# A new order of the first projection group, and the masks of attention group A added by VectorE

## Chip, cores and metric

One Trainium2 chip, all 8 of its cores. The time is the device time in microseconds of the slowest core, taken for the whole kernel (one launch).

## The reference

One step of a one-layer encoder over two requests: a prompt of 1024 rows, of which each core owns 128 and needs the keys and values of all, and a sample of 16 new rows a core with a cache. Model width 1024, four attention groups of four heads of 64:

```
xn = rmsnorm(x) * g_attn
q, k, v of groups A, B, C, D (and forget gates of D) = xn @ w_in
A  stick-breaking: z = q k / 8, mask k_pos < q_pos
   log_keep = where(mask, -softplus(z), 0); after = reversed cumsum(log_keep) - log_keep
   w = where(mask, exp(log_sigmoid(z) + after), 0); out = w v
B  sliding window with sinks; C  differential attention; D  attention with forget gates
h = x + concat(A, B, C, D) @ w_out
h = h + relu(rmsnorm(h) @ w_up)^2 @ w_down
h = h + sigmoid(h @ w_ple_gate) * (p @ w_ple_proj);  y = rmsnorm(h)
```

The new keys, values and log gates are outputs too.

## The kernel before

Every core does the same program. Its own 128 prompt rows are placed last (columns 896 to 1023 of the turned x, `OWN0` on), the 16 sample rows behind them, so `TOK` is 1040 columns; slots that lie in the future are masked. x comes turned, in four chunks of 260 columns (1040 KB each). ScalarE scales each chunk and rounds it to `x_hi`, VectorE subtracts to `x_lo` (step XS, two halves of a chunk each). A product of keys or values is then three matmuls in the type f32r (hi x hi, hi x lo, lo x hi; `three`, L1099), 8 blocks of the width 1024: 24 matmuls a tile. A value tile (step V, `values`) has 128 tokens as the stationary operand and 256 value columns moving; a key tile (step K, `keys`) has 128 key features stationary and 260 tokens moving. Query tiles (step Q) are plain f32, each operation two passes, 16 matmuls of 144 columns. Tiles go through two banks of PSUM in turn; a tile waits until the one two places before it is emptied.

The weights come as tiles of 512 KB through a ring of 4, issued by SP; values' and keys' weights are split into hi (ScalarE) and lo (VectorE) by step W. SP issues everything in one written order: first value tile weights, chunk 0 in two halves around the second, chunks 1 to 3, x rows 0 to 3, constants, then the first key weights, rows 4 to 8 (each when its slot is free), and the rest.

Group A is projected before the norm is known: its keys, values and queries are scaled afterwards. The x rows (512 KB each, four slots in the tile `work`) are squared and summed (step SQ: even ones by ScalarE, odd ones squared by GpSimd and summed by VectorE), step R makes 1/rms, and RT turns it by PE into rows. Then VectorE scales the keys (L849) and queries (L853), GpSimd the values (L549). `flat` (L308) lays the four chunks of x over tiles that are free at that time; chunk 2 lies in the keys of group A, chunks 0 and 3 and chunk 1 in keys and values of group C.

The order of all steps is one list, made by `schedule`; each engine runs through it and does its part of each step, in this order. Group A's projection runs alone (nine value tiles, then the four key tiles of block 0, the two query tiles, the four key tiles of block 1); then the projection of C is merged with the attention of A, that of D with C, that of B with D and B. A tick is one projected tile. A's scores for heads 0 and 1 stand behind the first value tile of C.

Attention of A, for each head (1024 keys): PE computes the scores of two heads (L1249) and adds the masks by multiplying with the identity (L1261, L1262, 512 columns each, f32r); ScalarE takes Abs, Exp, Ln (L740 to L744) from the scores; VectorE max-and-add (L973), the reversed running sum (L978) and the subtraction (L980); ScalarE the last Exp (L809); PE turns the weights (L1276) and weighs the values (L1294). Group D adds its gate sums by two matmuls a head (L1259) and the mask of the second half of the columns by another (L1262), for which GpSimd changes the last 128 columns of the mask after A. Group B needs its values and keys of the last tiles only; its value tiles 6 to 8 compute all 256 columns of the weights tile, whose first half are the key weights.

Behind the attention come the output projection (L1652) and the MLP and gate (L1631), 144 columns a matmul.

Of the kernel before, what the change touches and what calls it, by code (L numbers as in the profile page):

```python
# [39 lines left out]
P = 128  # L40
D = 1024
# [124 lines left out]
def schedule():  # L166
    def project(g):
# [60 lines left out]
def encoder(nc, i, o):  # L228
    with ExitStack() as ctx:
# [56 lines left out]
        with ExitStack() as mem, ExitStack() as early:  # L286
# [21 lines left out]
            flat = [KT[1][:, :, :].rearrange("p a n -> p (a n)"), V[1][:, :, :].rearrange("p a n -> p (a n)")[:, 0:KD * CH], KT[0][:, :, :].rearrange("p a n -> p (a n)")]  # L308
# [49 lines left out]
            x_in, x_rest = [sem(f"x_chunk_in{c}") for c in range(4)], sem("x_first_chunk_second_half_in")  # L358
# [15 lines left out]
            a_abs, a_exp, a_ln, a_sp, a_sum = (sem("stick_" + n) for n in ("abs", "exp", "ln", "softplus", "summed"))  # L374
# [7 lines left out]
            mask_set = sem("own_mask_changed")  # L382
# [110 lines left out]
            def keys_scaled(eng, g, j=0):  # L493

                evacuated(eng, first_key(g, j))
                if g == "A" and j == 0:
                    eng.wait_ge(k_scaled, 1)
# [3 lines left out]
            def pool_steps(pool, steps):  # L501
# [40 lines left out]
                def store_values(g):  # L542
                    x, at = BUF[g], (P if g == "B" else 0)
                    evacuated(pool, ("V", g, 8))
                    if g == "A":
                        pool.wait_ge(n_col, 1)
                        v, rest = V[x][:, 0:SLOTS, :], V[x][0:DEC_S, SLOTS, :]
                        nc.gpsimd.tensor_tensor(rest, rest, rcol[0:DEC_S, SLOTS:].broadcast_to((DEC_S, 2 * P)), ALU.mult).then_inc(v_scaled, 1)
                        nc.gpsimd.tensor_tensor(v, v, rcol[:, 0:SLOTS].unsqueeze(2).broadcast_to((P, SLOTS, 2 * P)), ALU.mult).then_inc(v_scaled, 1)  # L549
                        pool.wait_ge(v_scaled, 2)  # L550
# [20 lines left out]
                def finish_bias(g):  # L571
                    pool.wait_ge(bias_in[g], 80)
                    if g == "B":
                        pool.wait_ge(f_slots, 3)
# [29 lines left out]
                def change_mask():  # L604

                    pool.wait_ge(s_full, SCORES["A", SAMPLE - 1, 0] + 1)
                    pool.wait_ge(mask_in, 64)
                    nc.gpsimd.tensor_copy(mask[:, 3 * P:], own_masks[:, 1, :]).then_inc(mask_set, 1)

# [11 lines left out]
                for step in steps:  # L621
# [7 lines left out]
                    elif kind == "RT":  # L629
                        store_values("A")  # L630
                        new_keys("A", 0)
                    elif kind == "K" and step == first_key(step[1], step[2]) and step != first_key("A", 0):
# [11 lines left out]
                    elif kind == "FT":  # L644
# [3 lines left out]
                        for n in (1, 2):  # L648
                            pool.wait_ge(f_slots, n)
                            nc.gpsimd.tensor_scalar(fcum[n][64:65, :], slots[64:65, 0:fcum[n].shape[-1]], 0.0, None, ALU.mult).then_inc(f_slots, 1)  # L650
# [1134 lines left out]
```

## Time and profile before

| | us |
|---|---|
| median of 3 runs | 437.49 |
| all runs | 437.08, 437.49, 439.67 |
| the profiled execution, its own time | 438.66 |
| its span on the slowest core (4) | 436.8 |
| shortest span of a core (3) | 429.7 |
| PE busy, core 4 | 417.3 |
| VectorE busy | 168.7 |
| ScalarE busy | 125.7 |
| GpSimd busy | 60.1 |

The time of an execution is longer than the span, which runs from the first to the last instruction of a core. The span is cut into engines' busy time; matmuls overlap, so PE's busy time tells where PE had work, and the distance from one matmul's start to the next tells the price of one.

### The profile page before, as it was taken

The page shows a single profiled execution, that of the slowest core. Times are in us where ns is not written, and L with a number is a line of the kernel's source. Part 1 is how long each engine was busy: PE and PEld are TensorE (multiplying, and loading weights), DVE is VectorE, ACT ScalarE, POOL GpSimd, SP SyncE. Part 2 cuts the span into 40 slices and gives each one's busy share as a digit, 9 for nine tenths or more (in the row PEclk, how much of TensorE's full clock was granted, in tenths as well). Part 3 has the DMA queues.
Part 4 walks back from the last instruction along what each step waited for, and adds up shares of the span by engine and source line. Part 5 has one row for each costly group of instructions (what it writes and reads, how often), then busy time and mean ns, then how long its engine had stood idle before and what let it go on. Part 6 is the DMA issues. An engine that isn't in the chain of part 4 may idle for free.

```text
span 436.8 us, 8188 instructions; the slowest of 8 cores (429.7 to 436.8 us)
## 1 busy us (share of the span) xinstructions
PE 417.3 (96%) x3425; PEld 392.9 (90%) x3425; DVE 168.7 (39%) x352; ACT 125.7 (29%) x272; POOL 60.1 (14%) x77
## 2 busy tenths in 40 slices
PE   9899889699999999999999999999999999999992
PEld 8799889599899988889997778999999999999992
DVE  2665418364655348556434425441111100000035
ACT  2674303083731244415223435231111100000022
POOL 0004524400015100010064100000000000000032
PEclk9999989699999999999999999999999999999998
DMA  6992997411002501000540179887887837778501
GB/s 171 266 297 90 284 266 219 172 54 44 2 14 86 206 15 48 2 17 2 194 125 2 26 201 333 313 262 275 259 275 267 272 133 283 262 250 317 201 2 55
DMA packets 25925, 71.61 MB, mean 164 GB/s; under 512 B 3648, under 2 KB 9896, under 8 KB 25888
## 3 DMA queue, kind: packets, MB, share of 16 engines
q1 hardware_dynamic: 22528, 64.57, 44.9%
q0 software_dynamic: 2976, 6.22, 4.8%
q8 instruction: 28, 0.46, 0.5%
q10 hardware_dynamic: 384, 0.29, 0.2%
q14 instruction: 9, 0.07, 0.1%
HBM read 69.43 MB, written 3.32 MB: 167 GB/s over the span
## 4 chain that ended last, share of the span: by engine, by line
PE 79%; DMA 8%; DVE 5%; ACT 4%; SPq 2%; issue 1%; DVEq 0%; ACTq 0%
PE scores L1631 32%; PE projected L1100 9%; PE projected L1101 8%; PE projected L1102 8%; PE projected L1155 4%; PE scores L1249 4%; PE turned L1276 3%; DMA weight_ring<-w_k 3%; PE projected L1294 2%; DMA weight_ring<-w_q 2%; DMA keys_turned<-x_turned 2%; PE projected L1330 2%; PE scores L1652 2%; DVE keys_turned L849 1%; SPq L1455 1%; DMA work<-x_rows 1%
## 5 line engine op out<-in xcount | busy, mean ns | idle before, releaser
L1100 PE MATMUL projected<-w_values_hi,x_hi 128*128 128x256 f32 (+3 forms) x240 | 71.1, 296 | 6.4 <-DVE keys_turned L889 3.6
L1101 PE MATMUL projected<-w_values_lo,x_hi 128*128 128x256 f32 (+3 forms) x240 | 69.1, 288 | 0.0
L1102 PE MATMUL projected<-w_values_hi,x_lo 128*128 128x256 f32 (+3 forms) x240 | 69.1, 288 | 0.0
L1631 PE MATMUL scores<-h_times_gain,weight_ring 128*128 128x144 f32 x512 | 63.0, 286 | 0.0
L1631 PE MATMUL scores<-hidden,weight_ring 128*128 128x144 f32 x512 | 62.9, 286 | 0.0
L1631 PEld LDWEIGHTS scores<-h_times_gain,weight_ring 128*128 128x128 f32 x512 | 62.9, 190 | 0.0
L1631 PEld LDWEIGHTS scores<-hidden,weight_ring 128*128 128x128 f32 x512 | 62.8, 190 | 0.0
L1100 PE MATMUL projected<-x_hi,w_keys_hi 128*128 128x260 f32 x192 | 55.4, 289 | 0.1
L1102 PE MATMUL projected<-x_hi,w_keys_lo 128*128 128x260 f32 x192 | 54.2, 282 | 0.0
L1101 PE MATMUL projected<-x_lo,w_keys_hi 128*128 128x260 f32 x192 | 54.2, 282 | 0.0
L1100 PEld LDWEIGHTS projected<-w_values_hi,x_hi 128*128 128x128 f32 (+1 forms) x240 | 44.0, 183 | 10.6 <-issue 4.7
L1101 PEld LDWEIGHTS projected<-w_values_lo,x_hi 128*128 128x128 f32 (+1 forms) x240 | 44.1, 184 | 0.8
L1102 PEld LDWEIGHTS projected<-w_values_hi,x_lo 128*128 128x128 f32 (+1 forms) x240 | 44.1, 184 | 0.7
L1100 PEld LDWEIGHTS projected<-x_hi,w_keys_hi 128*128 128x128 f32 x192 | 36.1, 188 | 0.5 <-issue 0.2
L1101 PEld LDWEIGHTS projected<-x_lo,w_keys_hi 128*128 128x128 f32 x192 | 36.2, 188 | 0.0
L1102 PEld LDWEIGHTS projected<-x_hi,w_keys_lo 128*128 128x128 f32 x192 | 36.1, 188 | 0.0
L1505 POOL TENSOR_SCALAR x_own<-h_times_gain,gain_columns 128x144 f32<-128x144 f32 x8 | 5.5, 688 | 181.7 <-DVE h_times_gain L1600 181.7
L1589 DVE SCALAR_TENSOR_TENSOR hidden_relu<-scores,rms 128x144 f32<-128x144 f32 x32 | 9.7, 307 | 47.9 <-PE scores L1631 47.9
L1593 DVE TENSOR_TENSOR h_turned<-scores,h_turned 128x144 f32<-128x144 f32 x8 | 2.5, 308 | 60.3 <-PE scores L1631 60.3
L1530 ACT ACTIVATE hidden<-hidden_relu 128x144 f32<-128x144 f32 x32 | 10.1, 322 | 47.6 <-DVE hidden_relu L1589 47.6
L1533 ACT ACTIVATE x_own<-scores 128x144 f32<-128x144 f32 x8 | 2.3, 290 | 74.4 <-PE scores L1631 74.4
L1155 PE MATMUL projected<-x_own_normed,weight_ring 128*128 128x144 f32 x128 | 18.7, 307 | 3.3 <-DMA weight_ring<-w_q 3.3
(245 smaller groups left out, 582.8 us busy)
## 6 DMA issues: line engine op xcount, KB each, us to landing
weight_ring<-w_up SPq DMA_DIRECT2D x32, 512.0 KB, 4.9
weight_ring<-w_down SPq DMA_DIRECT2D x32, 512.0 KB, 4.7
weight_ring<-w_v SPq DMA_DIRECT2D x8, 512.0 KB, 5.2
work<-x_rows SPq DMA_DIRECT2D x8, 512.0 KB, 10.2
weight_ring<-w_q SPq DMA_DIRECT2D x8, 512.0 KB, 5.6
weight_ring<-w_out SPq DMA_DIRECT2D x8, 512.0 KB, 11.0
weight_ring<-w_ple_gate SPq DMA_DIRECT2D x8, 512.0 KB, 5.9
weight_ring<-w_k SPq DMA_DIRECT2D x6, 512.0 KB, 7.9
```

Of the source, the lines that this page charges most:

```text
L1100: nc.tensor.matmul(out, ah, bh, start=first, stop=False)
L1101: nc.tensor.matmul(out, ah, bl, start=False, stop=False)
L1102: return nc.tensor.matmul(out, al, bh, start=False, stop=last)
L1155: last = nc.tensor.matmul(bank(step)[:, 0:OWN], ring[:, t % RING, k * P:k * P + P], xown[:, k, :], start=k == 0, stop=k == KD - 1)
L1249: last = nc.tensor.matmul(scores_of(g, y, m)[:, cols], QT[x][rows, y // 2, 0:P], KT[x][rows, y // 2, cols], start=True, stop=g == "C", ski ...
L1276: last = nc.tensor.transpose(tb[0:hi - lo, y * P:(y + 1) * P], probs(g, u)[:, lo:hi], ident)
L1294: last = nc.tensor.matmul(bank(step)[HD * half:HD * half + HD, 0:P], V[x][:, SLOTS - nb + y, at:at + HD], PT[:, half, first:first + P], st ...
L1330: last = nc.tensor.matmul(bank(step)[:, 0:OWN], w[:, at:at + P], oT[:, k, :], start=n == 0, stop=n == 3)
L1530: nc.scalar.activation(hid[:, f, :], up[:, f % 4, :], ACT.Square).then_inc(hid_done, 1)
L1589: nc.vector.scalar_tensor_tensor(up[:, f % 4, :], product_bank(("up", f)), 0.0, r[:, 0, :], ALU.max, ALU.mult).then_inc(product_read(("up" ...
L1631: last = nc.tensor.matmul(product_bank(step), w[:, (k % KD) * P:(k % KD) * P + P], operand[:, k, :], start=k == 0, stop=k == blocks - 1)
L1652: last = nc.tensor.matmul(product_bank(step), w[:, at:at + P], oT[:, k, :], start=n == 0, stop=n == 3)
```

## The change

- Order of group A: values 0 and 1, key tile (0,0), values 2 and 3, key tile (0,1), values 4 and 5, key tile (0,2), values 6 to 8, key tile (0,3), both queries, then the key tiles of block 1. The first key weights are split directly behind the first value weights. A key tile of block 0 waits only for its own chunk of x.
- SP issues the first key weights before chunk 1 of x, chunk 1 in two halves, the second key weights before the x rows; x rows 0 to 3 and the constants wait until chunk 2 is split, since chunk 2 now lies in `work`; both query tiles are issued before rows 4 to 8.
- The scaling of A by 1/rms: keys and queries by VectorE as before, but in two steps (AS) behind key tiles (1,2) and (1,3); values by ScalarE, tile by tile, no longer by GpSimd.
- Masks of A's heads are no longer matmuls. VectorE adds the whole mask row block to the scores and writes the result to SBUF; the scores are free after that, and the later passes read the copy. The running sums overwrite their input.
- Group D: the slot mask of columns 512 to 895 goes into the row of the gate matmul, and the mask matmul is one of 128 columns; GpSimd's change of the mask is gone.
- Group B's value tiles multiply 128 columns instead of 256.

```diff
@@ schedule
-            out = [("TAB",), ("W", "v", g, 0), ("XS", 0, 0), ("W", "v", g, 1), ("XS", 0, 1), v[0], ("E", 0)]
-            out += [v[1], ("XS", 1, 0), ("XS", 1, 1), ("E", 1), v[2], ("XS", 2, 0), ("E", 2), ("XS", 2, 1), v[3], ("E", 3), ("XS", 3, 0)]
-            out += [v[4], ("E", 4), ("XS", 3, 1), v[5], ("E", 5), ("W", "k", g, 0), v[6], ("E", 6), v[7], ("SQ", 0), ("SQ", 1), ("E", 7), v[8], ("SQ", 2), ("SQ", 3), ("E", 8)]
-            squares = [[("SQ", 4)], [("SQ", 5)], [("SQ", 6), ("SQ", 7)], []]
-            for n, item in enumerate(k[0]):
-                out += [item] + squares[n]
-            out += [("W", "k", g, 1)] + q + [k[1][0], ("SQ", 8), ("R",), ("W", "v", nxt, 0), k[1][1], ("W", "v", nxt, 1), ("RT",)]
-            return out + k[1][2:]
+            def v_out(*ts):
+                return [s for t in ts for s in (v[t], ("E", t))]
+            out = [("TAB",), ("W", "v", g, 0), ("XS", 0, 0), ("W", "v", g, 1), ("XS", 0, 1), v[0], v[1], ("W", "k", g, 0), ("E", 0), ("E", 1)]
+            out += [("XS", 1, 0), k[0][0], ("XS", 1, 1), v[2], v[3], ("E", 2), ("E", 3), ("XS", 2, 0), k[0][1], ("XS", 2, 1)]
+            out += v_out(4) + [("XS", 3, 0), ("XS", 3, 1)] + v_out(5) + [k[0][2], ("SQ", 0), ("SQ", 1)]
+            out += v_out(6) + [("SQ", 2), ("SQ", 3)] + v_out(7, 8) + [("SQ", 4), k[0][3], ("SQ", 5), ("W", "k", g, 1), q[0], ("SQ", 6), q[1], ("SQ", 7)]
+            out += [k[1][0], ("SQ", 8), ("R",), ("W", "v", nxt, 0), k[1][1], ("W", "v", nxt, 1), ("RT",), k[1][2], ("AS", 0), k[1][3], ("AS", 1)]
+            return out
@@ chunks of x
-            flat = [..., ..., KT[0][:, :, :].rearrange("p a n -> p (a n)")]
+            flat = [..., ..., work[:, :, :].rearrange("p a n -> p (a n)")[:, 0:KD * CH]]
@@ ScalarE: values of A
+                def scale_first_values():
+                    act.wait_ge(n_col, 1)
+                    for t in range(SLOTS + 1):
+                        evacuated(act, ("V", "A", t))
+                        rows = P if t < SLOTS else DEC_S
+                        nc.scalar.mul(V[BUF["A"]][0:rows, t, :], V[BUF["A"]][0:rows, t, :], rcol[0:rows, t:t + 1]).then_inc(v_scaled, 1)
@@ VectorE: masks of A
+                    if g == "A" and u < SAMPLE:
+                        scores_full(dve, g, u)
+                        ...
+                        if u >= 2:
+                            dve.wait_ge(weights["A"], u - 1)
+                        nc.vector.tensor_tensor(second(g, u), scores_of(g, u), key_masks[:, :], ALU.add).then_inc(score_read_sem(g, u), 1)
@@ VectorE: sums
-                        nc.vector.tensor_tensor_scan(c[:, ::-1], b[:, ::-1], b[:, ::-1], 0.0, ALU.add, ALU.max).then_inc(a_sum, 1)
+                        nc.vector.tensor_tensor_scan(b[:, ::-1], b[:, ::-1], b[:, ::-1], 0.0, ALU.add, ALU.max).then_inc(a_sum, 1)
                         dve.wait_ge(a_sum, u + 1)
-                        nc.vector.tensor_tensor(c, z, c, ALU.subtract).then_inc(score_read_sem(g, u), 1)
+                        nc.vector.tensor_tensor(c, z, b, ALU.subtract).then_inc(a_left if u < SAMPLE else score_read_sem(g, u), 1)
@@ PE: values, keys
-                        last = three(bank(step)[0:hi - lo, 0:w], xh[:, k, lo:hi], xl[:, k, lo:hi], wvh[:, k, 0:w], wvl[:, k, 0:w], k == 0, k == KD - 1)
+                        last = three(bank(step)[0:hi - lo, at:w], xh[:, k, lo:hi], xl[:, k, lo:hi], wvh[:, k, at:w], wvl[:, k, at:w], k == 0, k == KD - 1)
-                    pe.wait_ge(x_lo, KD * 4)
+                    pe.wait_ge(x_lo, KD * (n + 1) if g == "A" and j == 0 else KD * 4)
@@ PE: scores of A and D
-                        else:
-                            nc.tensor.matmul(out[:, halves_of[0]], ident_r[:, :], slots[:, :], start=False, stop=True, skip_group_check=True)
-                        last = nc.tensor.matmul(out[:, halves_of[1]], ident_r[:, :], mask[:, :], start=False, stop=True, skip_group_check=True)
-                        last.then_inc(s_full, 1)
+                        nc.tensor.matmul(out[:, OWN0:SEQ], ident_r[:, :], own_masks[:, 1, :], start=False, stop=True, skip_group_check=True).then_inc(s_full, 1)
@@ SP
                             x_chunk(0, (4, KD))
-                            for c in range(1, 4):
+                        elif n == 2:
+                            x_chunk(1, (0, 4))
+                            x_chunk(1, (4, KD))
+                            for c in (2, 3):
                                 x_chunk(c, (0, KD))
+                        elif n == 3:
+                            sp.wait_ge(x_lo, KD * 3)
                             for t in range(4):
                                 x_rows(t)
                             ...
-                        elif n == 2:
+                        elif n == 5:
                             for t in range(4, SLOTS + 1):
                                 x_rows(t)
```

## Rows read from the trace of the kernel before

Times are microseconds from the start of the span of the core named; PE is the engine that multiplies, PEld its weight load, DVE VectorE, ACT ScalarE, POOL GpSimd, SP and the names ending in q the queues that issue DMAs.

**Rows 1.** First line of the page.

```profile
span 436.8 us, 8188 instructions; the slowest of 8 cores (429.7 to 436.8 us)
```

**Rows 2.** Timeline of PE: first scores on core 3, then on core 4 (start us, us).

```profile
78.04 1.99 PE L1249 MATMUL scores<-keys_turned,queries_turned 64*128 64x512 f32 x8
...
85.10 1.99 PE L1249 MATMUL scores<-keys_turned,queries_turned 64*128 64x512 f32 x8
```

**Rows 3.** Busy time by stretch, core 4; columns as in the first line.

```profile
core 4: us, PE busy (x) PEld busy (x) DVE busy (x) ACT busy (x) POOL busy (x), PEclk, DMA share, GB/s
...
18.10:23.50 5.40, 3.48 (x18) 3.51 (x18) 3.31 (x8) 3.59 (x9) 0.00 (x0) 0.69 0.85 256
...
53.00:62.30 9.30, 5.96 (x35) 5.89 (x35) 2.08 (x4) 2.10 (x3) 4.76 (x9) 0.82 0.98 249
...
70.00:79.72 9.72, 6.07 (x51) 5.84 (x50) 9.69 (x11) 0.00 (x0) 6.62 (x6) 0.92 0.75 195
...
79.72:85.20 5.48, 5.48 (x26) 5.29 (x26) 0.28 (x1) 0.00 (x0) 0.92 (x2) 0.52 0.49 192
...
94.00:130.00 36.00, 35.49 (x304) 32.41 (x305) 20.47 (x20) 17.17 (x26) 2.67 (x3) 1.00 0.06 20
...
286.00:428.00 142.00, 142.00 (x1160) 141.84 (x1158) 20.81 (x69) 15.71 (x49) 4.65 (x7) 1.00 0.67 231
```

**Rows 4.** Waits of PE, core 4 (total us, times, longest).

```profile
PE projected L1100 <- DVE keys_turned L889: 3.6, 1, 3.6
...
PE projected L1155 <- DMA weight_ring<-w_q: 3.3, 1, 3.3
...
PE projected L1100 <- issue: 1.9, 1, 1.9
```

**Rows 5.** Timeline of ScalarE, core 4: scaling of chunks 1 and 3.

```profile
18.89 3.33 ACT L671 ACTIVATE x_hi<-values,gain_columns 128x260 fp32r<-128x260 f32 x8 [1.78 <-DMA values<-x_turned]
...
28.20 1.73 ACT L671 ACTIVATE x_hi<-keys_turned,gain_columns 128x260 fp32r<-128x260 f32 x4 [0.34 <-DMA keys_turned<-x_turned]
```

**Rows 6.** Timeline of PE, core 4: 120 value matmuls lie between these two.

```profile
24.10 0.28 PE L1100 MATMUL projected<-w_values_hi,x_hi 128*128 128x256 f32 x1
...
38.24 0.28 PE L1100 MATMUL projected<-w_values_hi,x_hi 128*128 128x256 f32 x1
```

**Rows 7.** Timelines of VectorE, GpSimd and ScalarE, core 4: scaling, and x own.

```profile
32.86 1.36 DVE L828 TENSOR_TENSOR x_own_normed<-x_hi,x_lo 128x1152 f32<-128x1152 f32 x1
...
72.56 5.69 DVE L849 TENSOR_TENSOR keys_turned<-keys_turned,x_rstd 128x1040 f32<-128x1040 f32 x1
...
73.55 3.60 POOL L549 TENSOR_TENSOR values<-values,x_rstd_columns 128x2048 f32<-128x2048 f32 x1
...
85.21 0.47 ACT L720 ACTIVATE values<-projected,x_rstd_columns 128x256 f32<-128x256 f32 x1 [15.75 <-PE projected L1102]
```

**Rows 8.** Timelines of SP and GpSimd, core 4: row tiles 4 to 8, row tile 7.

```profile
39.66 6.33 SPq L1455 DMA_DIRECT2D work<-x_rows  x5
...
49.98 1.90 POOL L526 TENSOR_TENSOR work<-work 128x1024 f32<-128x1024 f32 x1 [1.43 <-DMA work<-x_rows]
```

**Rows 9.** Timeline of PE, core 4: masks of group A.

```profile
87.36 0.39 PE L1262 MATMUL scores<-key_masks,identity_rounded 128*128 128x512 f32 x1
...
87.82 0.39 PE L1262 MATMUL scores<-key_masks,identity_rounded 128*128 128x512 f32 x1
```

**Rows 10.** Timelines of ScalarE, PE and GpSimd, core 4: head 1, bias rows.

```profile
101.72 1.06 ACT L809 ACTIVATE work<-work 128x1024 f32<-128x1024 f32 x1 [3.60 <-DVE work L980]
...
103.98 1.03 PE L1276 MATMUL turned<-constants_in_sbuf,work 128*128 128x128 f32 x8
...
71.82 1.13 POOL L518 DMA_DIRECT2D bias_rows_repeated<-bias_rows  x1 [14.06 <-DMA bias_rows<-weights_turned]
```

**Rows 11.** Timeline of PE's weight loads, core 4.

```profile
192.47 0.30 PEld L1174 LDWEIGHTS projected<-gate_log_sums_before,ones 128*128 128x128 f32 x2 [0.17 <-issue]
...
192.68 0.30 PEld L1175 LDWEIGHTS projected<-gate_log_masked,constants_in_sbuf 128*128 128x128 f32 x2
```

**Rows 12.** DMA issues: KB, us from issue to landing.

```profile
key_masks<-slot_mask POOLq DMA_DIRECT2D x1, 256.0 KB, 11.0
```

More of the change, by code:

```diff
@@ L495, in keys_scaled @@
                 evacuated(eng, first_key(g, j))
-                if g == "A" and j == 0:
-                    eng.wait_ge(k_scaled, 1)
+                if g == "A":
+                    eng.wait_ge(k_scaled, j + 1)
             READY = 10
@@ L628, in pool_steps @@
                             table_store()
[L629 to L632, printed above, removed]
+                    elif kind == "AS":
+                        new_keys("A", step[1])
+                        if step[1] == 1:
+                            store_keys("A")
+                            store_values("A")
+                    elif kind == "K" and step[1] != "A" and step == first_key(step[1], step[2]):
                         new_keys(step[1], step[2])
@@ L666, in x_high @@
                 def x_high(c, half):
-                    act.wait_ge(x_rest if c == 0 and half else x_in[c], 16)
+                    act.wait_ge(x_rest[c] if c < 2 and half else x_in[c], 16)
                     if c == 0:
@@ L970, in attend_on @@
                     if g == "A":
-                        b, c, z = probs(g, u), second(g, u), scores_of(g, u)
+                        b, c = probs(g, u), second(g, u)
+                        z = c if u < SAMPLE else scores_of(g, u)
                         dve.wait_ge(a_ln, u + 1)
@@ L1248, in scores @@
                             rows = slice(first, first + HD // maps_of(g))
-                            last = nc.tensor.matmul(scores_of(g, y, m)[:, cols], QT[x][rows, y // 2, 0:P], KT[x][rows, y // 2, cols], start=True, stop=g == "C", skip_group_check=True)
-                            if g == "C" and cols.start:
+                            last = nc.tensor.matmul(scores_of(g, y, m)[:, cols], QT[x][rows, y // 2, 0:P], KT[x][rows, y // 2, cols], start=True, stop=g in "AC", skip_group_check=True)
+                            if g in "AC" and cols.start:
                                 last.then_inc(s_full, 1)
-                    if g == "C":
+                    if g in "AC":
                         return
@@ L1255, in scores @@
                         out = scores_of(g, y, m)
-                        if g == "D":
-                            for half, cols in enumerate(halves_of):
-                                nc.tensor.matmul(out[:, cols], picker[:, y:y + 1].broadcast_to((65, P)), fcum[half][0:65, :], start=False, stop=half == 0, skip_group_check=True)
-                        else:
-                            nc.tensor.matmul(out[:, halves_of[0]], ident_r[:, :], slots[:, :], start=False, stop=True, skip_group_check=True)
-                        last = nc.tensor.matmul(out[:, halves_of[1]], ident_r[:, :], mask[:, :], start=False, stop=True, skip_group_check=True)
-                        last.then_inc(s_full, 1)
+                        for half, cols in enumerate(halves_of):
+                            nc.tensor.matmul(out[:, cols], picker[:, y:y + 1].broadcast_to((65, P)), fcum[half][0:65, :], start=False, stop=half == 0, skip_group_check=True)
+                        nc.tensor.matmul(out[:, OWN0:SEQ], ident_r[:, :], own_masks[:, 1, :], start=False, stop=True, skip_group_check=True).then_inc(s_full, 1)
                 def turn_weights(step):
@@ L1341, in pe_steps @@
                         turn_rstd()
-                    elif step == ("V", "A", 0):
-                        first_values()
+                    elif kind == "V" and step[1] == "A" and step[2] < 4:
+                        if step[2] % 2 == 0:
+                            first_values(step[2])
                     elif kind == "V":
-                        if step != ("V", "A", 1):
-                            values(step)
+                        values(step)
                     elif kind == "K":
```

92 lines of the change are left out of this document (49 added, 43 removed).

## Prediction

> **What bounds the kernel now.** Begin with the cores: their spans go from 429.7 us (core 3) to 436.8 (core 4, whose profile is read here) [rows 1]. Then look for the place where they part. The first score matmul of group A starts at 78.04 us on core 3 and at 85.10 on core 4 [rows 2]: 7.06 apart, the whole difference in the spans. So everything behind the first scores takes the same time on a fast and on a slow core, and the first 85 us are what sets the slowest core. The table of stretches says why [rows 3]: from 94 to 130 us PE is busy 35.49 of 36.00, from 286 to 428 it is busy all the time (1160 matmuls of 144 columns in 142.00, 0.122 each). There only PE work that goes away counts. In the first 85 us PE is short of work three times: busy 3.48 of 5.40 at 18.1 to 23.5, 5.96 of 9.30 at 53.0 to 62.3, 6.07 of 9.72 at 70.0 to 79.7; and each time the granted clock falls (0.69, 0.82, then 0.52 at 79.72 to 85.20, where 26 matmuls take 5.48 us: mostly the 1.2 GHz level). The waits name the releasers [rows 4]: 1.9 us without one shown, which is the arrival of chunk 1 of x (its scaling starts at 18.89 [rows 5]); 3.3 for the first query weights; 3.6 for VectorE's scaling of the keys.
>
> How much is there? At full clock, 120 value matmuls lie between 24.10 and 38.24 [rows 6]: 0.118 each, so a tile of 24 costs 2.83. From 11.5 us (first value matmul) to 85.1 PE does 18 such tiles (9 values, 8 keys, 1 of group C), 32 query matmuls (32 x 0.122 = 3.9) and 18 small turning ones of 128 columns (2.1 at 0.12): 50.9 + 3.9 + 2.1 = 56.9 us of work in 73.6. So 16.7 us are idle or slow clock.
>
> **The new order of the first group.** I walk through it on core 4.
> Start: values 0 and 1 need chunk 0 and end at about 18.0, as now. Next stands key chunk 0, which needs the first key weights and chunk 0 of x only. That tile is now issued third, 512 KB ahead of chunk 1. x chunk 1 (1040 KB) arrives at 18.89 and chunk 3 at 28.20 after it [rows 5], two MB apart: some 4.5 us for 1 MB, so the key tile is in by about 16.2, and cast by ScalarE and split by VectorE, each about 1.2 us for 1024 columns (1.36 for 1152 [rows 7]), at about 18.6. Idle 0.6 instead of 1.9.
> Chunk 1 then arrives about 2.3 us later than now (21), in two halves, the first at 19; PE wants it at 21.4. Chunk 2 is wanted at 30 and in by 26, though VectorE does its second half only after it has emptied key tile 1 at 30.5: just in time. Chunk 3 (28.2 + 2.3, and its two passes wait behind E4) is wanted at 38.4 and split by 37.
> From 18.6 PE has 15 tiles of group A and one of C (16 x 2.83 = 45.3), the queries 3.9, the turns 2.1: 51.3, so scores at 69.9 if nothing is late.
> What can be late: x chunk 2 now lies in the tile that the x rows need, so SP holds the rows, and behind them the constants, both query tiles and rows 4 to 8, until chunk 2 is split, about 32; before, the rows went out right behind chunk 3. 2.1 MB of rows, 0.4 of constants and 1.0 of query weights at 4.5 us for 1 MB: the query weights land at 44 to 48; wanted at 49.8, 11 tiles after 18.6. That removes the 3.3 us wait. Rows 4 to 7 follow at 48 to 54. Before, the ones issued from 39.66 had row tile 7 in at 49.98 [rows 8]. On VectorE the reduction of tile 5 now stands ahead of the split of the second key weights: tile 5 in at 50, GpSimd's square 1.90, the reduction and the split 1.22 each: 54.3, then the first queries are emptied, and key tile (1,0) starts at 54.8 where PE wants it at 53.7. This is the tightest place. I take 1.1 us of wait here, and 1.5 us more for the slowest of the eight cores and for clock lost with it. Bounds: 0 (rows land at the pace of [rows 8]) to 7 (both the wait and a fallen clock at two places, as in [rows 3]).
> End: the key scaling. It takes 5.69 us for 1040 columns while GpSimd multiplies the values from 73.55 on (3.60); a multiplication of 1152 columns, also with both inputs in SBUF, took 1.36 [rows 7]. The values are now scaled by ScalarE, which waits 15.75 us before 85.21 (9 pieces at 0.47, 4.2 us, behind the first weights of C). So the scaling costs 1.25 + 0.5 for the queries: key tile (1,2) is emptied at 64.7, (1,3) at 67.6, and all is scaled at 68.3, before the scores of 69.9. Were 5.69 its own price, the scores would wait until about 72.3.
> The Trainium skill (SBUF — State Buffer, Who interferes with whom) says that a VectorE instruction with two SBUF inputs and a GpSimd instruction that reads SBUF exclude each other, the second waiting for the first. The 5.69 beside 1.36 agrees. By that rule the squares that stay on GpSimd can also hold back a split by 1.90, which would make the wait at key tile (1,0) up to 1.9 longer.
> Scores then start at 69.9 + 2.6 = 72.5 on the slowest core: 12.6 us earlier than 85.1.
>
> **Masks of group A on VectorE.** PE loses 8 matmuls of 512 columns at 0.23 (two lie between 87.36 and 87.82 [rows 9]): -1.9. They are on the path. VectorE gains 4 adds of 1024 columns at about 1.2; it is 20.47 of 36 us busy in that part [rows 3], so as work they hide. As latency they count: the scores are full 0.9 earlier, the add costs 1.2, hand-overs 0.4: ScalarE starts 0.7 later after the start of the scores. For head 1 the exp ended at 102.78 and PE turned it at 103.98 [rows 10]: 1.2 of slack, less 0.9 (PE is faster) less 0.7: PE waits 0.4. Bounds 0 to 1.5. Between scores and turning of heads 2 and 3 lie as many tiles and more small steps, so nothing is counted there. Sums in place save a buffer and no time; the scan stays the same instruction. Two more releases come near. The slot mask lands 11.0 us after its issue [rows 12]; GpSimd issues it behind its last square, now about 54, then about 58: 69, just before the scores. ScalarE's first pass waits for the bias rows, landed at 71.82 [rows 10] and then, 4 us later, at about 75.8, as it falls due.
>
> **Masks of group D.** Four matmuls go from 512 to 128 columns; the slot mask of the second half goes through the row that the gate matmul already reads, and GpSimd's chain there has one more tiny link, hidden with about 1 us of slack behind B's values. **Values of group B.** 72 matmuls go from 256 columns to 128. What does one of 128 cost? No row has this type at under 256 columns. The weight loads give a floor: four loads of 128 columns in a row, before matmuls of only 44 and 40 columns, start some 0.11 apart (two pairs 0.21 apart, 192.47 and 192.68) [rows 11]. So two tiles go from 0.118 to 0.110: 48 x 0.008 = 0.4. The third has 16 columns of weights and is free of that floor: at half the columns, 24 x 0.059 = 1.4. Together -1.8; ends -4.2 (half for all 72) and, if the short form took the double pass that plain f32 takes, 0.22 each: 72 x 0.10 = +7.2. D: 4 x (0.23 - 0.11) = -0.5; ends -0.7 and 0. I take -1.8 since the load rows are the nearest.
> The Trainium skill (TensorE: Matmul & The Clock Gate, Back-to-back issue gap) gives 81 ns for a 128-column matmul with its weight load in a stream. That would make the values 72 x 0.037 = 2.7 instead of 1.8 and the time 0.9 lower. The 0.11 of our rows is f32 weights, and it decides here.
>
> **Sum.** The profiled execution took 438.66 us, its span is 436.8, so 1.9 lie around it. -12.6 -1.9 +0.4 -0.5 -1.8 = -16.4: 422.3 for that execution. It was 1.2 above the median of 437.49; against the median the same sum gives 421.1.
>
> **The rivals.**
> A. Short f32r matmuls cost the double pass. For: nowhere in the trace is this type used with fewer than 256 columns, 144-column operands go in plain f32. Against: what the rows show of short matmuls, 0.11 apart at 40 columns, is explained by the weight loads alone [rows 11]. B's values +7.2 instead of -1.8, D 0 instead of -0.5: 421.1 + 9.5 = 430.6. Chance 0.15.
> B. The sums of squares take over as the bound: rows start on SP only at 32 us, in one queue, and PE waits at the queries, at key (1,0), or at the turn of the rstd. For: the DMA engines were full (share 0.98) from 53 to 62.3 [rows 3]. Against: the bytes are the same, and chunk 2 is split when the queue has just run dry. With 4 us more of waits and a half clock behind it (24 matmuls at 0.21 instead of 0.118, 2.3 us): 427. Chance 0.20, a quarter of that so late (9 us or more) that the time is within 1%.
> C. Slower than before: the same SP wait, but the slots of the rows decide. Each of rows 4 to 7 waits for a reduction that now stands behind a key or value tile in VectorE's order, so each round of row, square, reduction costs a PE tile and a DMA. It decides if the last sum is ready after 60 + 16 = 76 us; at 80 the time is 441. Against: the reductions stand three tiles apart at most, that is 8.5 us. Chance 0.03.
> The forecast has 0.60, and 0.02 is left for a still faster outcome.
>
> **Range and chances.** The forecast's own bounds: no stall at all 418.5, and B's values at half 416; with 5 us more of stalls 426. Rival B lies inside up to 427, rival A at 430.6. I reach from 416.5 to 431. A measurement of this kernel tells about 1% from nothing. Faster by over 1% (under 433.1): 0.60 + 0.15 + 0.15 + 0.02 = 0.92. Within 1%: 0.05. Slower: 0.03.
>
> **What will show it.** In the changed profile: the first score matmul at 70 to 75 us on every core, and the cores closer together; no wait for query weights; the 1040-column scaling at 1.3 us; clock near 1 from 11 to 85 us; a PE wait, if there is one, ahead of the second key block, released by VectorE's split; four adds of 1.2 in group A and no mask matmuls; turning of head 1 with a short wait on ScalarE; B's value matmuls 0.11 apart (0.22: rival A). From first scores to the end 351.7 now, about 348 then. Wrong if the first scores come after 80 us.

## The result, and the profile after

The changed kernel takes 431.67 us (median of 4 runs, 429.89 to 433.41), the kernel before 438.56 beside it (437.08 to 439.67): ratio 0.9858, 95% interval 0.9809 to 0.9907. A second chip gave 0.989 (0.9863 to 0.9917). It is faster, by 6.9 us where 16.4 were forecast, and its time is 0.7 us above the upper end of the range.

The spans and the mean clock of the cores:

```profile
core 0: 426.0 us, clock 0.989
...
core 3: 428.6 us, clock 0.984
core 4: 430.5 us, clock 0.984
core 5: 421.6 us, clock 0.992
```

Timeline of PE, the first scores on core 4 and on core 5:

```profile
78.81 0.70 PE L1271 MATMUL scores<-keys_turned,queries_turned 64*128 64x512 f32 x2
...
69.89 1.56 PE L1271 MATMUL scores<-keys_turned,queries_turned 64*128 64x512 f32 x6
```

As in [rows 1, 2] the cores part ahead of the first scores. Core 5 has them at 69.89, close to the sum without a stall (69.9); core 4 at 78.81 instead of 72.5. Subtract the first scores' start from the span: 430.5 - 78.81 = 351.7 is left on core 4, and the same on cores 3 and 5; 426.0 - 75.81 = 350.2 on core 0 and the other four. Before, it was 351.6 to 351.9; about 348 was forecast. So there are two misses: 6.3 us ahead of the scores on the slowest core, and 2.2 to 3.7 behind them.

Waits of PE on core 4 (total us, times, longest), which answer to [rows 4]:

```profile
PE projected L1122 <- DVE queries_turned L907: 5.4, 1, 5.4
PE projected L1122 <- ACT values L712: 2.6, 2, 2.2
```

The waits for the query weights (3.3) and for the key scaling (3.6) are gone; these two are there instead. Stretches of core 4, then the first two key tiles of block 1 on core 5, where PE hardly waited (0.4):

```profile
core 4: us, PE busy (x) PEld busy (x) DVE busy (x) ACT busy (x) POOL busy (x), PEclk, DMA share, GB/s
54.20:59.60 5.40, 0.00 (x0) 0.00 (x0) 3.77 (x4) 2.76 (x5) 4.82 (x5) 0.86 0.48 151
59.60:67.90 8.30, 8.29 (x49) 8.29 (x50) 2.43 (x8) 2.17 (x5) 4.54 (x8) 0.68 0.93 255
...
88.90:96.10 7.20, 7.20 (x48) 7.20 (x49) 7.03 (x6) 2.79 (x5) 1.63 (x4) 0.77 0.51 151
```

```profile
53.09:58.94 5.85, 5.85 (x49) 5.85 (x49) 2.46 (x7) 2.53 (x7) 5.84 (x9) 1.00 0.89 317
```

The same 48 matmuls take 8.2 us on core 4 and 5.85 on core 5. The wait costs 5.4 and the low clock behind it another 2.4. (The remaining 1.5 us between the two cores lies earlier: PE begins key tile (0,0) at 18.82 on core 4, at 17.32 on core 5.)

What ended the wait: timelines of VectorE and GpSimd, core 4.

```profile
55.83 1.22 DVE L839 TENSOR_REDUCE x_squares_sums<-work 128x1 f32<-128x1024 f32 x1 [5.11 <-POOL work L525]
56.97 2.37 DVE L890 TENSOR_TENSOR w_keys_lo<-weight_ring,w_keys_hi 128x1024 fp32r<-128x1024 f32 x1
59.26 0.51 DVE L907 TENSOR_SCALAR queries_turned<-projected 128x144 f32<-128x144 f32 x2
...
53.91 1.89 POOL L525 TENSOR_TENSOR work<-work 128x1024 f32<-128x1024 f32 x1 [8.32 <-DMA work<-x_rows]
56.37 1.89 POOL L525 TENSOR_TENSOR work<-work 128x1024 f32<-128x1024 f32 x1 [0.56 <-DMA work<-x_rows]
```

Row tile 5 is in at 53.91 (50 was forecast). Its reduction stands ahead of the split, and the split takes 2.37 instead of 1.22, as GpSimd squares row tile 7 beside it. The Trainium skill (SBUF — State Buffer, Who interferes with whom) says that a VectorE instruction with two SBUF inputs and a GpSimd instruction that reads SBUF contend for a port that only one of them has at a time. The trace agrees: the square ends at 58.26, 1.29 us after the split's start, and the split takes 1.15 more than 1.22. The queries are emptied behind the split, and then PE may go on.

The second wait: ScalarE, core 4, then PE.

```profile
85.24 1.04 ACT L742 ACTIVATE work<-work 128x1024 f32<-128x1024 f32 x1
86.31 1.06 ACT L744 ACTIVATE work<-work 128x1024 f32<-128x1024 f32 x1
87.40 1.06 ACT L746 ACTIVATE work<-work 128x1024 f32<-128x1024 f32 x1
88.36 0.46 ACT L712 ACTIVATE values<-projected,x_rstd_columns 128x256 f32<-128x256 f32 x1
```

```profile
88.87 0.58 PE L1122 MATMUL projected<-w_values_hi,x_hi 128*128 128x256 f32 x1 [2.22 <-ACT values L712]
```

ScalarE empties value tile 1 of group C only behind Abs, Exp and Ln of both heads. They now start behind VectorE's adds, and PE has no masks to multiply and comes sooner, so PE waits 2.2 us on every core (before: 0.6), and 0.4 once more later. On cores 3, 4 and 5 the clock is low behind it (0.77 in the last stretch of the table above); on the other five the 48 matmuls behind it take 5.8 us instead of 7.2 to 7.3. The wait of 0.4 that was forecast at the turning of head 1 is not there.

As forecast came the key scaling (5.69 in [rows 7]), the values' scaling, and the short matmuls of group B:

```profile
73.65 1.23 DVE L860 TENSOR_TENSOR keys_turned<-keys_turned,x_rstd 128x1040 f32<-128x1040 f32 x1
```

```profile
69.33 3.70 ACT L719 ACTIVATE values<-values,x_rstd_columns 128x256 f32<-128x256 f32 x9
```

```profile
231.14 0.22 PE L1122 MATMUL projected<-w_values_hi,x_hi 128*16 128x128 f32 x1
231.20 0.22 PE L1123 MATMUL projected<-w_values_lo,x_hi 128*16 128x128 f32 x1
231.25 0.22 PE L1124 MATMUL projected<-w_values_hi,x_lo 128*16 128x128 f32 x1
```

### The profile page after: what moved, and what is told of

Same layout as the page of the kernel before. It is cut to its first block, busy times and chain, and to the rows that moved or that the text cites. A ratio compares the mean times of both kernels' runs of the same rounds, so it can differ in the third digit from the quotient of the medians.

```text
span 430.5 us, 8185 instructions; the slowest of 8 cores (421.6 to 430.5 us)
## 1 busy us (share of the span) xinstructions
PE 411.2 (96%) x3417; PEld 388.5 (90%) x3417; DVE 169.8 (39%) x356; ACT 129.0 (30%) x281; POOL 52.6 (12%) x75
## 4 chain that ended last, share of the span: by engine, by line
PE 82%; DMA 7%; DVE 4%; ACT 3%; POOL 1%; issue 1%; SPq 0%; DVEq 0%; ACTq 0%
PE scores L1653 33%; PE projected L1122 10%; PE projected L1123 10%; PE projected L1124 10%; DMA work<-x_rows 4%; PE scores L1271 4%; PE turned L1293 3%; PE projected L1179 3%; DMA keys_turned<-x_turned 3%; PE projected L1311 2%; PE projected L1347 2%; PE scores L1674 2%; ACT work L744 1%; PE projected L1335 1%; ACT work L742 1%; POOL work L525 1%
## 5 line engine op out<-in xcount | busy, mean ns | idle before, releaser
L1122 PE MATMUL projected<-w_values_hi,x_hi 128*128 128x256 f32 (+5 forms) x240 | 68.9, 288 | 3.4 <-ACT values L712 2.2
L1123 PE MATMUL projected<-w_values_lo,x_hi 128*128 128x256 f32 (+5 forms) x240 | 67.2, 281 | 0.0
L1124 PE MATMUL projected<-w_values_hi,x_lo 128*128 128x256 f32 (+5 forms) x240 | 67.1, 281 | 0.0
L1122 PE MATMUL projected<-x_hi,w_keys_hi 128*128 128x260 f32 x192 | 56.7, 296 | 5.9 <-DVE queries_turned L907 5.4
L1123 PE MATMUL projected<-x_lo,w_keys_hi 128*128 128x260 f32 x192 | 55.3, 288 | 0.0
L1123 PEld LDWEIGHTS projected<-w_values_lo,x_hi 128*128 128x128 f32 (+1 forms) x240 | 43.0, 179 | 0.7
L1124 PEld LDWEIGHTS projected<-w_values_hi,x_lo 128*128 128x128 f32 (+1 forms) x240 | 43.0, 179 | 0.5
L1122 PEld LDWEIGHTS projected<-x_hi,w_keys_hi 128*128 128x128 f32 x192 | 37.3, 194 | 6.8 <-DVE queries_turned L907 5.6
L1124 PEld LDWEIGHTS projected<-x_hi,w_keys_lo 128*128 128x128 f32 x192 | 37.3, 194 | 0.0
L901 DVE TENSOR_TENSOR keys_turned<-projected,x_rstd 128x260 f32<-128x260 f32 (+1 forms) x19 | 8.1, 428 | 25.5 <-PE projected L1124 25.3
```

Of the source, the lines that this page charges most:

```text
L1122: nc.tensor.matmul(out, ah, bh, start=first, stop=False)
L1123: nc.tensor.matmul(out, ah, bl, start=False, stop=False)
L1124: return nc.tensor.matmul(out, al, bh, start=False, stop=last)
```

## The experiments

The theory: the gain is cut by VectorE's order ahead of key tile (1,0) with a low clock behind it, and by ScalarE's queue in group A's stage. Unless stated, an edit is made to the changed kernel, and ratios are to the kernel before on the same chip, with the 95% interval behind them. The core that comes last changes from one execution to the next, so a trace tells what one execution did and not always what the median is made of.

**1. The split ahead of the reductions.**

```diff
-("SQ",4), k[0][3], ("SQ",5), ("W","k",g,1), q[0], ("SQ",6), q[1], ("SQ",7)
+k[0][3], ("W","k",g,1), q[0], q[1], ("SQ",4), ("SQ",5), ("SQ",6), ("SQ",7)
```

> The second key weights are split and both query tiles emptied ahead of the reductions of row tiles 5 and 7. Theory (the wait of 5.4 us ahead of key tile (1,0), 3.7 to 4.5 on most cores, and the low clock behind it come from VectorE's order): the wait is under 0.5 us, the 48 matmuls behind it take 5.7 us instead of 8.1 (core 4) and 7.3 (core 0), a new wait of 1 to 2.5 us stands ahead of the turning of 1/rms, which needs the last row sums; first scores 72 to 74 us on every core but 5 and 7; the time 3.5 to 6 us under the changed kernel's, about 427. Rival (the late row tiles set the pace whatever the order): the whole wait only moves to the turning of 1/rms, the first scores come under 1.5 us earlier, time above 430.

Measured: 425.81 us, 0.9724 (0.9691 to 0.9757). First scores at 69.99 to 71.51 on all cores. The wait ahead of key tile (1,0) is 0.4 on core 5 and under 0.3 elsewhere, the 48 matmuls take 5.85 us on seven cores and 6.0 on core 4, and the turning of 1/rms waits on one core only, 0.46, not the 1 to 2.5 that I had expected. The time is 5.9 us under the changed kernel's, as the theory has it. The order alone is enough to remove the wait: the rows land as late as before. Splits of core 4 and core 0, and GpSimd beside the latter:

```profile
51.51 1.23 DVE L890 TENSOR_TENSOR w_keys_lo<-weight_ring,w_keys_hi 128x1024 fp32r<-128x1024 f32 x1 [0.70 <-ACT w_keys_hi L697]
...
50.69 2.46 DVE L890 TENSOR_TENSOR w_keys_lo<-weight_ring,w_keys_hi 128x1024 fp32r<-128x1024 f32 x1 [0.70 <-ACT w_keys_hi L697]
...
50.18 1.89 POOL L525 TENSOR_TENSOR work<-work 128x1024 f32<-128x1024 f32 x1 [7.76 <-DMA work<-x_rows]
```

Even doubled, on core 0, the split is done in time here. Of the wait of 5.43 in the changed kernel the collision took 1.15.

**2. The gap filled with matmuls:** `keep_clock(14)` ahead of key tile (1,0).

> The changed kernel with 14 matmuls of ones (128 columns, float32, some 0.2 us each) ahead of key tile (1,0), inside the wait. Theory (the low clock behind the wait is due to the idle time in it): the 48 matmuls of key tiles (1,0) and (1,1) take 5.7 to 6.3 us on core 4 instead of 8.1, first scores there 1.8 to 2.4 us earlier (76.5 to 77.0), on core 0 about 1.2 earlier; core 5, which hardly waits, 2.5 later; time 1 to 2 us less. Rival (the clock falls for another reason): 8 us as before, and no gain.

Measured: 429.36 us, 0.9823 (0.9781 to 0.9864). PE on core 0:

```profile
54.05 3.29 PE L1184 MATMUL scores<-ones 128*128 128x128 f32 x28
58.69 0.39 PE L1122 MATMUL projected<-x_hi,w_keys_hi 128*128 128x260 f32 x1 [1.35 <-DVE queries_turned L907]
```

```profile
58.69:64.54 5.85, 5.85 (x48) 5.85 (x49) 2.36 (x7) 2.09 (x5) 4.52 (x8) 1.00 0.97 212
```

The 48 matmuls take 5.83 to 5.86 on every core, although PE still idles up to 1.35; without the filling 7.24 to 8.24 on the six cores that waited over 3 us. PE starts them at 56.3 to 58.7, 57.3 in the mean, against 57.4 in the changed kernel (53.1 to 59.6). So it was the idle time in the gap that brought the low clock to what follows. Behind the wait for value tile 1, which is still 2.2, the clock is low on six cores here, against three in the changed kernel's trace. First scores come at 73.1 to 75.5, and the medians' intervals overlap, so the edit's gain is seen in the trace, not in the time.

**3. SyncE's queue kept full:** `x_rows(3)` and the constants ahead of the wait for chunk 2.

> The changed kernel, but SyncE issues row tile 3 and the constants, whose places chunk 2 does not use, ahead of its wait for chunk 2's split, and only row tiles 0 to 2 behind it. Theory (the queue runs dry during SyncE's wait, and so the row tiles 4 to 8 come late): row tile 5 lands 1.5 to 3 us earlier than 53.9 on core 4, the wait ahead of key tile (1,0) falls from 5.4 to 2.5 to 4, first scores 2 to 4 us earlier; time 1.5 to 3 us less. Rival (row tiles 4 to 8 are held by the squares of tiles 0 to 3 or by the chip's bandwidth, not by the dry queue): row tile 5 within 0.7 us of before, no gain.

**4. The order alone:** masks of A and D on TensorE, sums as before.

> The changed kernel with the masks of A and D back on TensorE and the sums as before; order, scalings and B's value tiles as changed. Theory: first scores as in the changed kernel (78.8 on core 4), the wait for value tile 1 about 1.2 us instead of 2.6 in sum, the rest of group A 2 us longer; together within 1 us of the changed kernel's time, 6 us or more under the kernel before. Rival (the masks' move itself carries a good part of the gain): 2 us or more above the changed kernel.

Both ran on a chip with a lower clock (0.94 to 0.96 over the span; last section), where the changed kernel did not run, so they are read beside each other; ahead of the first scores they differ in SyncE's order only. Fuller queue: 0.9823 (0.9758 to 0.9888). Order alone: 0.9862 (0.9803 to 0.9921). GpSimd's square of row tile 5 on core 4, with the fuller queue and then with the order alone:

```profile
47.16 1.89 POOL L525 TENSOR_TENSOR work<-work 128x1024 f32<-128x1024 f32 x1 [4.93 <-DMA work<-x_rows]
...
51.99 1.89 POOL L526 TENSOR_TENSOR work<-work 128x1024 f32<-128x1024 f32 x1 [7.07 <-DMA work<-x_rows]
```

On the eight cores it starts at 46.5 to 49.9 with the fuller queue, and at 49.4 to 54.0 with SyncE's wait first. The wait at key tile (1,0) is at most 0.36 us against up to 3.46, less than the theory had, and the first scores come at 72.4 to 74.7 against 72.5 to 79.5. So SyncE's wait did make the rows late. It is the second half of the cause: either the rows come earlier, or the split does not stand behind them; each removes the wait. That the fuller queue saves time is not told by the ratios, whose intervals overlap.

The kernel called the order alone also has the new scalings and group B's narrow tiles. Its ratio is that of the changed kernel on another chip (0.9858), so no gain of the masks' move is seen; its wait at value tile 1 is 0.64, where 1.2 was expected.

**5. Head 1's passes one tile later on ScalarE** (value tile 1 emptied between the heads).

> ScalarE empties group C's value tile 1 between the two heads' Abs, Exp and Ln instead of behind both. Theory: the wait of 2.2 us (TensorE for ScalarE's emptying at 86.4) and the one of 0.36 are gone or under 0.5 together, the clock does not fall behind it on cores 4 and 5 (5.65 us for the 48 matmuls instead of 7.1); the time 2 to 3.5 us under the changed kernel's, about 429. Rival (head 1's chain, 0.5 us later, turns the gain into a wait at the turning of its weights): under 1 us.

Measured: 430.46, 0.9829 (0.9794 to 0.9864), an interval that holds the changed kernel's 0.9858. Behind the scores the trace shows a gain: span less first scores is 349.7 to 349.8 on all eight cores, and no clock falls there. The wait of 2.22 fell to 0.72, and a new one stands at the turning, as the rival had it, core 4:

```profile
81.76 0.38 PE L1122 MATMUL projected<-w_values_hi,x_hi 128*128 128x256 f32 x1 [0.72 <-ACT values L712]
89.58 1.09 PE L1293 MATMUL turned<-constants_in_sbuf,work 128*128 128x128 f32 x8 [1.03 <-ACT weights_turned L777]
```

**6. Edits 1 and 5 together.**

> Both edits. Theory: the two gains add, 5.5 to 9 us under the changed kernel's time, 423 to 426 us. Rival (a later wait, on the caches, the stores or ScalarE, takes one of them back): no better than the better one alone, 427 or more.

Measured: 425.37, 0.9717 (0.9669 to 0.9766). The time lies in the theory's range, but by the ratio it is hardly better than the early split alone (0.9724), so the medians do not show that the two gains add. By the trace 349.7 to 350.4 us lie behind the first scores on seven cores and 351.2 on one, against 350.2 to 353.8 in experiment 1.

**7. Early split, and VectorE empties value tile 1.** One `tensor_scalar` by 1/rms.

> The second key weights split ahead of the reductions, and VectorE, which is idle then, empties group C's value tile 1 in place of ScalarE. Theory (what the changed kernel loses there is ScalarE's queue alone): no wait of 2.2 us, no low clock behind it, first scores 70 to 71.5; 2 to 4 us less than with the early split alone (ratio 0.972), so 0.964 to 0.969, near 423 us. Rival (a later wait takes it back, as a wait of 1.0 us at the turning did when ScalarE emptied the tile between the heads): ratio 0.970 or more.

Measured: 424.42, 0.9724 (0.9696 to 0.9751). The theory missed. In this trace (five cores) and in that of experiment 1 (three), ScalarE's first Abs waits for something that I had called harmless, the store of the bias table's rows; core 0 of experiment 1:

```profile
74.53 1.06 ACT L742 ACTIVATE work<-work 128x1024 f32<-128x1024 f32 x1 [3.72 <-DMA bias_rows<-weights_turned]
```

It is up to 6.03 us here. GpSimd issues this 12 KB store last of ten transfers; on that core it landed 13.8 us after its issue. With scores at 79 nothing waited for it; at 70 it is late. But the profiled execution is the slowest of the six (426.92, the others 424.0 to 424.8), so its waits are not what the median is made of.

**8. Early split, and that store issued ahead of GpSimd's first square.**

> Early split as before; besides, GpSimd issues the 12 KB store of the table rows ahead of its first square instead of behind nine input transfers. Theory (ScalarE's first Abs waits up to 6 us for that store once the scores come at 70 us): no wait of ScalarE for it on any core, the wait for value tile 1 2.2 us everywhere (3.2 at most before), slowest core at 422 to 423 us; ratio 0.967 to 0.970. Rival (that wait is on few cores, and the median is set by something else): 0.972 as without it.

Measured: 425.19, 0.9734 (0.9699 to 0.9769). ScalarE's wait is gone, and the wait at value tile 1 is 2.2 on all cores. But core 0 of the profiled execution waits for another transfer of the same queue, the slot mask:

```profile
74.80 1.56 PE L1272 MATMUL scores<-keys_turned,queries_turned 64*128 64x512 f32 x6 [3.45 <-DMA key_masks<-slot_mask]
```

That core has the longest span, 425.0; the others 419.8 to 423.2. The slot mask landed 15.6 us after its issue at 58.94. Behind it GpSimd issues a transfer of 1536 KB that needs the store, the repeated bias rows, at 62.54 instead of 74.72 (core 0 of experiment 1); whether this one held the mask is not shown. The edit takes the store's wait away and nothing from the ratio (0.9724 without it): the rival came, not the theory.

**9. The same, with VectorE's emptying.**

> Early split, early store of the table rows, VectorE empties group C's value tile 1. Theory (ScalarE's queue holds TensorE, and the table's store hid that in the run before): waits of 0.4 (value tile 3) and 1.4 us (turning) in place of 2.2, all cores within 2 us of each other, 1 to 2 us under the run without VectorE's emptying, ratio 0.963 to 0.968. Rival (the chain Abs to Exp of head 1 is the bound, whoever empties the tile): within 0.5 us of it.

Measured: 424.37, 0.9718 (0.9675 to 0.9762). The waits came as the theory had them; the time did not, at 0.8 us under that of experiment 8, between theory and rival. Core 4:

```profile
82.08 0.38 PE L1126 MATMUL projected<-w_values_hi,x_hi 128*128 128x256 f32 x1 [0.35 <-ACT values L713]
90.27 1.09 PE L1297 MATMUL turned<-constants_in_sbuf,work 128*128 128x128 f32 x8 [1.40 <-ACT weights_turned L778]
```

Span less first scores is now 349.9 to 350.0 on all cores. In experiment 8 it is 350.2 on four and 351.6 to 351.7 on the other four, where the clock fell behind the wait; here it falls on none. Against the 350.2 the gain is 0.2 to 0.3: of the 2.2 + 0.4 of wait, 0.35 + 0.4 stay and 1.40 comes new. The profiled execution is the fastest of the six (422.94, all cores within 1.8 us). In three of the others one core is at 423.4 to 425.2, and no trace shows why. ScalarE's copy of head 0's turned weights stands behind head 1's last Exp, which waits for VectorE's subtraction.

**10. As 8, with the masks on TensorE.**

> Early split, early store, masks of groups A and D on TensorE as in the kernel before. Theory (group A's stage is bound by ScalarE's and VectorE's chain, so the masks' 2 us on TensorE fill its waits): within 0.003 of the ratio with the masks on VectorE, the wait for value tile 1 0.6 us. Rival (the masks' move gives its 2.4 us): 0.005 or more above.

Measured: 423.78, 0.9696 (0.9659 to 0.9733), the lowest of all, though its interval overlaps those of 8 and 9. It is 0.0038 under the ratio of experiment 8, where within 0.003 was expected; the rival, which had it above, did not come. Spans of 420.2 to 421.5; span less scores 350.4 to 350.5. Core 4:

```profile
79.75 0.39 PE L1116 MATMUL projected<-w_values_hi,x_hi 128*128 128x256 f32 x1 [0.64 <-ACT values L720]
```

The masks on TensorE cost 0.2 to 0.5 us behind the scores, not 2.4 (350.4 against 350.2 in experiment 8 and 349.9 in 9), and behind the gap of 0.64 the clock fell on no core. Without the early store the same kernel gave 426.8, 0.9763 (0.9729 to 0.9797):

> Early split, with the masks of groups A and D back on TensorE. Theory (the masks' move is worth nothing net in this kernel): same ratio as the early split alone, 0.972, within 0.003, the wait for value tile 1 being 0.6 to 1.3 us instead of 2.2. Rival (the masks' move gives its 2.4 us): 0.977 or more.

That is 0.004 above the early split alone, a little outside the theory's 0.003. In its trace ScalarE's first pass waits for the store on six cores, up to 5.11 us; with the early store it waits on none. So with the masks on TensorE the early store lowered the ratio by 0.0067, where with VectorE's masks it lowered nothing; the two intervals just touch, and why the two kernels differ in this is open.

**11. The masks alone, on the kernel before.**

> The kernel before with the masks alone moved: group A's masks added by VectorE, sums in place, group D's own mask of 128 columns. Theory: first scores as before (85.1 on core 4), group A gains 2 us on TensorE and gives nearly all back where ScalarE empties group C's value tile 1 (a wait of about 2 us instead of 0.6), D gives 0.7; 0 to 1.5 us under the kernel before. Rival (the masks on VectorE cost nothing): 2.5 to 3 us.

> The kernel before with the masks' move alone, again, beside kernels whose clock is known. Theory: ratio 0.995 to 1.003, the wait for value tile 1 2.2 us on every core. Rival: 0.993 or less.

Measured: 1.0038 (0.9998 to 1.0077) and, on another chip, 1.0035 (1.0009 to 1.0062): no gain, rather a loss of 1.5 us, a little more than either theory allowed. The wait for value tile 1 is 2.2 on every core, as expected. On the second chip span less first scores is 351.3 to 351.4 on five cores, so 0.4 gained, and 352.8 to 353.1 on the other three, so 1.1 to 1.4 lost. The stretch behind the wait, on a core of either kind:

```profile
91.21:98.40 7.19, 7.19 (x61) 7.19 (x62) 7.09 (x7) 2.80 (x4) 0.00 (x0) 1.00 0.21 73
```

```profile
89.80:97.00 7.20, 7.20 (x48) 7.20 (x49) 7.05 (x6) 2.81 (x5) 0.00 (x0) 0.76 0.23 73
```

61 matmuls in it or 48, by the clock. What the move gains (0.4) is less than what the clock takes (1.5 to 1.8) where it falls. That the median's 1.5 is made of this is argued, not shown: the slowest core of the profiled execution was one with 351.3.

**12. Group B's value tiles 256 wide again.** On the chip with the lower clock the times scattered (445.9 to 492.0) and say nothing. Again, beside the changed kernel once more:

> The changed kernel with group B's value tiles 256 columns wide. Theory: 1.6 us longer between the 220th us and the end, ratio 0.003 to 0.004 above the changed kernel's beside it; the interval may not tell that from nothing, so the trace decides: 0.118 us and 0.12 us (16 rows) for each of these matmuls instead of 0.111 and 0.06. Rival: no difference in the trace either.

> The changed kernel once more, so that the other runs of this chip have it beside them. Ratio to the kernel before 0.981 to 0.991 as measured; first scores 73 to 79 us, the waits of 2.2 us for value tile 1 on every core.

Measured: 433.66, 0.9926 (0.9905 to 0.9948) beside 432.19, 0.989. The narrow tiles are worth 1.5 us by the medians, and 1.15 by the trace: span less first scores, on cores that kept the clock, is 351.35 instead of 350.2. So the theory came, but for 0.4 of its 1.6. Tile 8's matmuls on core 4 start 0.06 apart in the changed kernel (its lines are above) and 0.115 here, twice as far:

```profile
229.21 0.28 PE L1122 MATMUL projected<-w_values_hi,x_hi 128*16 128x256 f32 x1
229.33 0.28 PE L1123 MATMUL projected<-w_values_lo,x_hi 128*16 128x256 f32 x1
229.44 0.28 PE L1124 MATMUL projected<-w_values_hi,x_lo 128*16 128x256 f32 x1
```

## Why the prediction was wrong

1. *First scores without a stall, 69.9.* The sum was nearly right, and core 5's 69.89 is partly luck: PE begins key tile (0,0) there at 17.32 instead of 18.6, waits 0.4, and then takes 0.9 more than the 51.3 of the sum, in which a key tile stands at 2.83 and measured 2.92 (5.85 for two). Experiment 1 brought every core to 70.0 to 71.5.
2. *"I take 1.1 us of wait here, and 1.5 us more."* This step failed, in size: the place and the releaser were named, but it measured 5.4 + 2.4 on core 4 where 1.1 + 1.5 stood, which is 5.2 of the 6.3 us missed ahead of the scores; the bound of 7 was passed too. The other 1.1: PE was through with the queries at 54.2, not 53.7, and the tiles behind took 0.6 more. Row tile 5 came at 53.9 instead of 50. Experiment 3 shows that SyncE's wait made the rows late; in the changed kernel its queue had run dry:

```profile
25.00:30.00 5.00, 5.00 (x44) 5.00 (x43) 1.60 (x4) 2.79 (x8) 0.00 (x0) 1.00 0.31 118
30.00:35.00 5.00, 5.00 (x45) 5.00 (x44) 3.01 (x9) 2.90 (x8) 0.00 (x0) 1.00 0.03 5
```

The DMA share (the last column but one) is 0.31 and 0.03, where the kernel before had 0.97 and 0.71; I had read the same bytes as the same arrival. The collision with GpSimd, which stood in the text at up to 1.9 and outside the sum, took 1.15. And for the clock only a part of 1.5 us was taken, where [rows 3] already had 0.69, 0.82 and 0.52 at the three places where PE was short of work.

3. *Slack that a gain uses up.* I had the slot mask at 69 and the bias rows at 75.8 and let them pass as "just before" and "as it falls due". With the scores at 79 both were in time, so this is no part of the miss. With the scores at 70 engines wait for them, up to 6.03 us (experiments 1, 7 and 8).
4. *Masks of A, -1.9, and "PE waits 0.4".* This step failed too. The matmuls are gone, but the path of the wait was wrong: I followed head 1's weights, where no wait came, and not ScalarE's queue, in which the emptying of value tile 1 stands behind both heads' passes. That gave back 2.0 (waits of 2.6 in sum instead of 0.6), and 1.5 more on three cores by the clock. Experiments 10 and 11 put the move of both groups' masks at 0.2 to 0.5 us gained, or 1.1 to 1.4 lost where the clock falls.
5. *B's values -1.8, D -0.5.* The unit prices held: on core 4, 48 matmuls between 220.71 and 226.02, 0.111 each, and 0.06 in the 16-row tile, 1.6 to 1.7 in all; the end of the kernel kept 1.15 of it (a wait of 0.27 at 231.75 takes part of the rest). D's share is not told apart from A's.
6. *Rivals.* A (double pass, 0.15) did not occur. B (rows and SyncE's queue become the bound, 427, 0.20) is what happened ahead of the scores, with a higher price: 4 more of waits and 2.3 of clock were given to it, and 5.4 + 2.4 in all came; it too left out what was lost behind the scores. C did not occur.

The outcome was B and a miss in group A's stage that no rival held. The range was built from one stall's bounds, and so left out a second stall with a low clock behind it.

## What to carry to other kernels

Where a queue has to wait before it issues transfers that it issued freely before, price the time in which it is dry. Then look at the engine that uses those transfers last, and at what stands behind that use in its order. Before counting work taken off the critical engine, list everything queued on the helper engines ahead of the release that this engine needs next, in program order, and not only the chain that the change touches. Moving a deadline forward by 9 us (79 to 70 here) makes late what was merely slow: look for the small transfer that is issued last.

## What was not expected of the hardware

In the changed kernel a gap of PE of 3.7 us (core 0) was followed by 48 matmuls at a mean clock of 0.77, one of 5.4 us (core 4) by 0.68. A gap of 4.6 us with 28 short passes in it, and so only 1.35 us idle, was followed by 1.00 (experiment 2). A gap of 2.2 us was followed by 0.77 on some cores and by 48 matmuls at full speed on others. What tells the two apart is not shown.

On one chip, the one of experiments 3 and 4, the granted clock was also low where PE was never idle. Order alone, core 4:

```profile
26.00:54.00 28.00, 28.00 (x226) 27.48 (x226) 12.89 (x32) 13.87 (x31) 5.68 (x3) 0.92 0.70 214
290.00:330.00 40.00, 40.00 (x293) 40.00 (x293) 5.54 (x18) 5.81 (x18) 0.00 (x0) 0.88 0.77 237
```

Between 25 and 35 us the granted clock of that core reads 0.81. The kernel before took 449.1 us on this chip against 436.9 to 438.6 on the others. No run here shows the cause; it is why kernels are compared only with runs on their own chip.
